# Half-time release of key buffers, and key block 4 behind all of own block 4

**Profiler page.** One profiled execution on the slowest core, in us unless ns is written; L12 is line 12 of the kernel. 1 busy time (PEld: TensorE's weight loads), 2 busy tenths in 40 slices (PEclk: granted clock), 3 DMA queues, 4 the chain that ended last, 5 costly groups with the idle time before them and its releaser, 6 DMA issues.

```text
span 889.0 us, 9390 instructions; the slowest of 8 cores (884.3 to 889.0 us)
## 1 busy us (share of the span) xinstructions
PE 747.4 (84%) x4094; PEld 400.7 (45%) x4094; DVE 191.7 (22%) x337; ACT 151.0 (17%) x256; POOL 2.1 (0%) x7
## 2 busy tenths in 40 slices
PE   4999999999998999999999898666766966666665
PEld 2656553746475888346545432111111411133454
DVE  4756534242325221511011200000000000000000
ACT  5524302131313222440001100000000100000000
POOL 0000000000000000000000000000000000000000
PEclk9999999999999999999999999999999999999999
DMA  8973959997989999999999999999999999999994
GB/s 274 334 268 123 319 171 324 342 345 243 322 286 319 347 339 351 334 340 346 342 334 344 338 343 337 344 337 344 339 343 338 342 344 339 338 344 343 335 341 136
DMA packets 39496, 281.65 MB, mean 317 GB/s; under 512 B 4384, under 2 KB 4640, under 8 KB 5536
## 3 DMA queue, kind: packets, MB, share of 16 engines
q1 hardware_dynamic: 39024, 278.70, 92.7%
q10 hardware_dynamic: 432, 2.36, 0.8%
HBM read 280.51 MB, written 0.52 MB: 316 GB/s over the span
## 4 chain that ended last, share of the span: by engine, by line
PE 55%; DMA 41%; DVE 1%; SPq 1%; ACT 1%; issue 1%; DVEq 0%
DMA ring<-w_stream 41%; PE acc L770 18%; PE key L836 5%; PE key L837 5%; PE key L838 5%; PE fold L930 3%; PE key L980 3%; PE key L996 3%; PE acc L767 2%; PE aux L910 1%; PE aux L911 1%; PE aux L912 1%; PE fold L785 1%; PE key L910 1%; PE aux L882 1%; SPq L687 1%
## 5 line engine op out<-in xcount | busy, mean ns | idle before, releaser
L770 PE MATMUL acc<-ring,hid 128*64 128x128 f32 (+2 forms) x1024 | 128.8, 393 | 67.5 <-DMA ring<-w_stream 65.4
L770 PE MATMUL acc<-ring,normT 128*64 128x512 f32 (+1 forms) x576 | 129.1, 583 | 47.9 <-DMA ring<-w_stream 47.9
L770 PEld LDWEIGHTS acc<-ring,hid 128*64 128x64 f32 x1024 | 64.4, 140 | 126.4 <-DMA ring<-w_stream 94.2
L770 PEld LDWEIGHTS acc<-ring,normT 128*64 128x64 f32 x576 | 37.7, 137 | 133.1 <-DMA ring<-w_stream 72.2
L770 PE MATMUL acc<-ring,h_ext 128*64 128x512 f32 x384 | 87.1, 597 | 0.0
L836 PE MATMUL key<-xg_hi,w_hi 128*128 128x512 f32 x192 | 78.3, 408 | 4.6 <-DVE ring_low L1468 4.6
L837 PE MATMUL key<-xg_lo,w_hi 128*128 128x512 f32 x192 | 76.6, 399 | 0.0
L838 PE MATMUL key<-xg_hi,ring_low 128*128 128x512 f32 x192 | 75.7, 394 | 0.0
L770 PEld LDWEIGHTS acc<-ring,h_ext 128*64 128x64 f32 x384 | 25.8, 136 | 52.9 <-issue 52.9
L1169 ACT ACTIVATE part<-acc 128x512 f32<-128x512 f32 (+1 forms) x17 | 9.9, 584 | 229.8 <-PE acc L770 229.8
L836 PEld LDWEIGHTS key<-xg_hi,w_hi 128*128 128x128 f32 x192 | 36.6, 191 | 22.0 <-issue 8.0
(11 more groups left out here) (236 smaller groups left out, 663.0 us busy)
## 6 DMA issues: line engine op xcount, KB each, us to landing
ring<-w_stream SPq DMA_DIRECT2D x255, 1024.0 KB, 32.7
x_raw<-x_all SPq DMA_DIRECT2D x4, 1024.0 KB, 14.3
x_nat<-x_rows SPq DMA_DIRECT2D x4, 1024.0 KB, 15.4
memg<-mem_all ACTq DMA_DIRECT2D x2, 1024.0 KB, 14.8
ring<-w_stream SPq DMA_DIRECT2D x2, 512.0 KB, 31.1
x_ext<-x_own SPq DMA_DIRECT2D x1, 608.0 KB, 21.3
masks<-tables SPq DMA_DIRECT2D x1, 434.0 KB, 22.4
dist<-tables SPq DMA_DIRECT2D x1, 256.0 KB, 21.3
```

What stands on the lines that cost most here:

```text
L770: ins = nc.tensor.matmul(bank[acc][e * TOK:(e + 1) * TOK, 0:half], src[:, k, :], w[:, e * half:(e + 1) * half], start=k == 0, stop=k == nk ...
```

**Old kernel.**

| what | value |
|---|---|
| median of 3 runs | 890.13 us (889.45 to 890.61) |
| the profiled execution | 890.82 us, span 889.0 us |
| busy share of the span | PE 84%, VectorE 22%, ScalarE 17% |
| DMA traffic | 281.65 MB, mean 317 GB/s |
| weight load, issue to landing | median 32.7 us |
| stretch 700 to 800 us | PE busy 64.0 us, DMA share 1.00, 342 GB/s |

**Computes.**

```python
h = rms_norm(x, norm_mix); z = h @ w_in
aq, ak, av, mqk, mv, mo, mi, mf, ga, gm = split_cols(z)
att = diff_attention(aq, ak, av, lam, slopes)      # causal, ALiBi; all 512 keys
hm = mlstm(mq, mk, mv, mi, mf)                     # mq, mk from silu(conv(mqk))
y = sigmoid(ga) * (att @ w_attn_br) + sigmoid(gm) * (hm @ w_mlstm_br)
x = x + y @ w_out
x = x + cross_attention(rms_norm(x), rms_norm(mem)) @ w_co
x = x + square(relu(rms_norm(x) @ w_up)) @ w_down
return rms_norm(x, norm_final)
```

**Patch.** Two places open at the half of key block 5 (with rows 0 and 1 of x loaded then) and two at its end, in place of three at the end; one more place opens at `w_split`, of which one of the two ends at `cq`. Key block 4 moves behind all eight units of own block 4, key block 2 ahead of the last unit of own block 1, and own block 6 gives six units, not five, to the stretch ahead of the mixing. `x_cut` 0 and 1 move ahead of those six. The score maps `wT` are packed without their empty part, mixed x has three buffers in place of four, and the second half of the memory's rows is loaded later, by a step of its own. The last group of each key block does the first bank's tiles first.

```diff
-LATER = {"x_sum0": 1, "mweight1": 3, "keys": 3, "w_split": 1, "mix3": 1, "mix7": 1, "mix11": 1, "mix15": 1, "memory": 1,
+LATER = {"x_sum0": 1, "mweight1": 3, "keys_half": 2, "keys": 2, "w_split": 2, "mix3": 1, "mix7": 1, "mix11": 1, "mix15": 1, "memory": 1,
          "branches": 2, "x1": 1, "cmix": 1}
-PASSING = {"x_sum0": (("own", "mbr", 1, 0),), "mweight1": (("own", "abr", 0, 0), ("own", "out", 1, 0)), "w_split": (("own", "abr", 1, 0),)}
+PASSING = {"x_sum0": (("own", "mbr", 1, 0),), "mweight1": (("own", "abr", 0, 0), ("own", "out", 1, 0)), "w_split": (("own", "abr", 1, 0), ("own", "cq", 0, 0)),
+           "keys": (None, ("own", "abr", 0, 0))}
...
-FRONT = [("own", 1, 0, 8), ("keys", 2), ("own", 2, 0, 8), ("own", 3, 0, 4), ("keys", 3), ("own", 3, 4, 8), ("own", 4, 0, 4), ("keys", 4),
-         ("own", 4, 4, 8), ("own", 5, 0, 8), ("keys", 5), ("own", 6, 0, 5)]
+FRONT = [("own", 1, 0, 7), ("keys", 2), ("own", 1, 7, 8), ("own", 2, 0, 8), ("own", 3, 0, 4), ("keys", 3), ("own", 3, 4, 8), ("own", 4, 0, 8), ("keys", 4),
+         ("own", 5, 0, 8), ("keys", 5), ("own", 6, 0, 6)]
...
+            if (step, numbers) == HALF_KEYS:
+                ends["keys_half"] = unit
...
+                if place == len(FRONT) - 1:
+                    self.add("x_cut", 0)
+                    self.add("x_cut", 1)
...
-                self.later += [("score", heads[0])] + [None] * (block < 5) + [("score", heads[1]), None, None] + [None] * (block < 5) + [("weight", block - 2)]
+                self.later += [None] * (block == 2) + [("score", heads[0])] + [None] * (block < 5) + [("score", heads[1]), None, None] + [None] * (block < 5) + [("weight", block - 2)]
+                if block == 5:
+                    self.slot()
         self.drain()
-        self.add("x_cut", 0)
-        self.add("x_cut", 1)
...
-        self.add("mem_load")
+        self.add("mem_load", 0)
 
         self.add("norms")
         self.later = [None, ("att",)]
-        self.own(FIRST["abr"] - 1, 5)
+        self.own(FIRST["abr"] - 1, 6)
         self.add("hm")
-        self.later += [("mem_sq", 0), None, ("mem_sum", 0), ("mem_sq", 1), None, ("mem_sum", 1), ("mem_gain", 0), ("mem_rs",), ("mem_gain", 1),
-                       ("mem_gain", 2), ("mem_nat",), ("mem_gain", 3)]
+        self.add("mem_load", 1)
+        self.later += [("mem_sq", 0), None, ("mem_sum", 0), ("mem_gain", 0), None, None, ("mem_sq", 1), None, ("mem_sum", 1), ("mem_rs",),
+                       ("mem_gain", 1), ("mem_nat",)]
...
-    part = [place(f"part{b}", [P, BLK]) for b in range(2)]
+    rp = region(4 * KB)
+    part = [place(f"part{b}", [P, BLK], rp + 2 * KB * b) for b in range(2)]
...
-    wT = place("wT", [P, NT, MIXES * TOK], rw)
-    wT_lo = place("wT_lo", [P, NT, MIXES * TOK], rw, F32R)
+    wT = place("wT", [P, SEEN_END], rw)
+    wT_lo = place("wT_lo", [P, SEEN_END], rw, F32R)
...
-    x_nat_hi = [place(f"x_nat_hi{b}", [P, NT, P], r1 + (32 + 2 * b) * KB, F32R) for b in range(2)]
-    wT_hi = place("wT_hi", [P, NT, MIXES * TOK], r1 + 36 * KB, F32R)
-    memg = place("memg", [P, KD, MEM], r1 + 32 * KB)
+    x_nat_hi = [place(f"x_nat_hi{b}", [P, NT, P], rw + (8 + 2 * b) * KB, F32R) for b in range(2)]
+    wT_hi = place("wT_hi", [P, SEEN_END], r1 + 48 * KB, F32R)
+    memg = place("memg", [P, KD, MEM], r1 + 48 * KB)
     mem_sq = place("mem_sq", [P, 8, MEM], r1 + 24 * KB)
-    hid = place("hid", [P, D_FF // P, TOK], r1 + 32 * KB)
+    hid = place("hid", [P, D_FF // P, TOK], r1 + 48 * KB)
...
-    mixed = [place(f"mixed{b}", [P, MIXES, TOK], r3 + 3 * KB * b) for b in range(4)]
+    mixed = [place(f"mixed{b}", [P, MIXES, TOK], start) for b, start in enumerate((r3, r3 + 3 * KB, rp))]
     ckT, cv = place("ckT", [P, CH, MEM], r3), place("cv", [P, MT, BLK], r3 + 4 * KB)
     cqT, coT = place("cqT", [P, CH, TOK], r3 + 8 * KB), place("coT", [P, CH, TOK], r3 + 9 * KB)
     c_diag = place("c_diag", [P, PAIRS, P], r3 + 10 * KB)
-    mem_ss = place("mem_ss", [P, 2, MEM], r3 + 11 * KB)
+    mem_ss = place("mem_ss", [P, 2, MEM], r3 + 6 * KB)
     relu = [place(f"relu{b}", [P, EIGHT, TOK], r3 + (11 + 2 * b) * KB) for b in range(2)]
-    late = [r2 + 8 * KB, r2 + 16 * KB, r2 + 24 * KB, r3 + 16 * KB, r0, r1 + 48 * KB, r1 + 56 * KB, r2, r1, r1 + 8 * KB,
+    late = [r2 + 8 * KB, r2 + 16 * KB, r2 + 24 * KB, r3 + 16 * KB, r1 + 32 * KB, r1 + 40 * KB, r0, r1 + 56 * KB, r2, r3 + 8 * KB, r1, r1 + 8 * KB,
...
-                    for c in ((0, 1), (2,), (3,))[slot - PLAN.opened["keys"]]:
-                        load(x_nat[c][:].rearrange("p t d -> p (t d)"), x_rows[c], nat_loaded[c])
+                    for c in ((2,), (3,))[slot - PLAN.opened["keys"]]:
+                        load_rows(c)
+                elif freed == "keys_half":
+
+                    sp.wait_ge(group_used, 5 * (GROUPS - 1) + GROUPS // 2)
+                    load_rows(slot - PLAN.opened["keys_half"])
...
+                    order = [(j, m) for j in range(GROUP) for m in range(2)]
+                    if (u, group) == (1, 8 // GROUP - 1):
+                        order.sort(key=lambda pair: pair[1])
+                    for j, m in order:
...
+                    (c,) = numbers
+                    if c == 0:
+                        read_out("aux1", ("mix", KD - 1))
+                    else:
+                        name, count = PLAN.last_in(PLAN.opened["keys"] + 1)
+                        act.wait_ge(unit_used if name is None else full[name], count)
+                    load(memg[:, 8 * c:8 * c + 8, :].rearrange("p k t -> p (k t)"), mem_all[c], mem_loaded[c])
...
+            def scale_maps(first):
+
+                for t in range(NT):
+                    src = bank["aux1"][:, t * P:(t + 1) * P].rearrange("p (e s j) -> p e s j", e=2, s=PARTS)[:, :, t:, :]
+                    dst = wT[:, packed(t, seen(t))].rearrange("p (s h j) -> p h s j", h=MIXES, j=SPAN)[:, first:first + 2, :, :]
+                    ins = ts(dst, src, rs_nat[:, t:t + 1], None, ALU.mult)
+                return ins
```

More of the change, by code:

```diff
@@ L76 @@
 BANK_COLS = MIXES * TOK // 2
+HALF_KEYS = ("key", (5, 0, 8 // GROUP - 1))
+SEEN_END = MIXES * SPAN * (1 + 2 + 3 + 4)
 OWN = (
@@ L168, in ring, with last_in @@
                     for slot, limit in zip(new, PASSING.get(stage, ())):
-                        until[slot] = starts[limit]
+                        if limit is not None:
+                            until[slot] = starts[limit]
                     self.opened[stage] = opened
                     opened += count
+    def last_in(self, slot):
+        unit = max(u for u, (s, _, _) in enumerate(self.slots) if s == slot)
+        return self.release[unit]
     def turn(self, bank):
@@ L616, in seen, with packed @@
         return slice(t * MIXES * SPAN, MIXES * TOK)
+    def packed(t, columns):
+        first = sum(MIXES * (TOK - SPAN * before) for before in range(t)) - seen(t).start
+        return slice(first + columns.start, first + columns.stop)
     def mixed_bank(name):
@@ L635, in load_x, with load_rows @@
                 load(x_raw[c][:].rearrange("p k t -> p (k t)"), x_all[c], x_loaded[c])
+            def load_rows(c):
+                load(x_nat[c][:].rearrange("p t d -> p (t d)"), x_rows[c], nat_loaded[c])
             for u in range(len(PLAN.units)):
@@ L829, in _ @@
                     place_of, _, low = low_parts(g)
-                    for j in range(GROUP):
+                    order = [(j, m) for j in range(GROUP) for m in range(2)]
+                    if (u, group) == (1, 8 // GROUP - 1):
+                        order.sort(key=lambda pair: pair[1])
+                    for j, m in order:
                         k = 8 * u + GROUP * group + j
                         pe.wait_ge(xg_ready, k + 1)
[L833 to L840, removed]
+                        of = j * 256 + m * P
+                        hi, lo = w_hi[g % (AHEAD + 1)][:, of:of + P], low[:, place_of.start + of:place_of.start + of + P]
+                        nc.tensor.matmul(bank[f"key{m}"][:], hi, xg_hi[:, k, :], start=k == 0, stop=False)
+                        nc.tensor.matmul(bank[f"key{m}"][:], hi, xg_lo[:, k, :], start=False, stop=False)
+                        ins = nc.tensor.matmul(bank[f"key{m}"][:], lo, xg_hi[:, k, :], start=False, stop=k == KD - 1)
+                        if k == KD - 1:
+                            ins.then_inc(full[f"key{m}"], 1)
                     if (u, group) != (1, 8 // GROUP - 1):
@@ L909, in _ @@
                             last = seen(t + 1).start >= first + BANK_COLS
-                            nc.tensor.matmul(dst, x_hi, wT_hi[:, t, columns], start=t == 0, stop=False, skip_group_check=True)
-                            nc.tensor.matmul(dst, x_hi, wT_lo[:, t, columns], start=False, stop=False, skip_group_check=True)
-                            ins = nc.tensor.matmul(dst, x_lo, wT_hi[:, t, columns], start=False, stop=last, skip_group_check=True)
```

(23 more changed lines are left out.)

**Estimate beforehand.** From about 500 us the weight stream was taken to set the time, so only DMA time won in the front counts: 6.8 us plus 1 for key block 2, 890.1 - 7.8 = 882.3, called 883 us, range 878 to 888.2.

**Outcome.** Faster: a run takes 0.57% less time than it did.

The changed kernel takes 884.5 us (884.22 and 884.79; runs in which cores had a lower granted clock are left out here and below), against 889.9 us before: a ratio of 0.9943, 95% interval 0.9923 to 0.9963. On a second chip the same pair gave 0.9945 (0.9922 to 0.9967). The prediction was 883 us, between 878 and 888.2.

The account below looks back on a forecast made before the run.

Parts of the forecast that it names:

- The 6.8 us: DMA time won in the front from the holes at key blocks 4 and 5: 9.9 - 3.1 = 6.8 us.
- The split between the two holes: Key block 4's hole was to shrink from 6.2 to about 1.7 us, block 5's from 3.7 to about 1.4.
- The half-time release: At key block 5, two rows of x and two weight loads start about 11 us earlier: 12 us of traffic.
- the one on key block 2: Key block 2 one unit earlier in the stream shortens the wait for its load by at most 3 us; counted as 1.
- The give-back: Some of the lead may be lost when the ring fills in the mixing stage; 882.3 us was therefore rounded to 883.
- The danger named: From 300 to 450 us, regrouped places and later memory load hold the stream up some 10 us: 892 us; slower 0.09.

**Why the prediction was right, and where it missed.**

The main cause: in the front, up to 272 us, the weight stream stands still less, and from there to 860 us it hardly stands still in either kernel, so its lead at 272 us is still there at 860 us. A hole is here the time in which the core's DMA engines stand empty, the length of a stretch times (1 - DMA share). In the mean of the cores all holes fell from 41.2 to 35.5 us, 5.7 us, and the time by 5.4 us, from 889.9 to 884.5 us. The two holes that the change acts on, at key blocks 4 and 5, fell from 5.9 to 2.4 us and from 3.6 to 0.4 us, 6.7 us together; the prediction had 6.8. Ahead of them, from 48 to 132 us, the holes grew by 1 us, from 29.4 to 30.4 us, which the prediction did not have.

That the numbers lie so close is in part luck. The 6.8 us were worked out from core 0, and on core 0 the two holes fell by 5.2 us only, from 9.9 to 4.7. The mean span of the cores fell by 7.5 us in the profiles, and on a second chip the holes fell by 7.1 us and the time by 4.5 us.

Point by point:

- That the time is won in the stream and not in TensorE's own work held. TensorE is busy 745 us, before 747, and 278.3 MB are loaded by 860 us against 276.0, which at 340 GB/s is a lead of 6.8 us.
- The split between the two holes was off and made up for itself: 1.7 us were forecast to stay at block 4 and 1.4 at block 5; 2.4 and 0.4 stayed in the mean, 4.1 and 0.6 on the core that the forecast was read from. The half-time release was to let two rows of x start 11 us earlier; on that core they start 7 us earlier, because block 5 itself ends 3 us later there.
- The step that missed is the one on key block 2: an earlier load of its first unit was counted as 1 us. With block 2 alone put back in its old place the kernel ran at 0.9941 of the time before, the change as a whole at 0.9945 on the same chip. That shows no gain, though a single us is within the intervals (0.9917 to 0.9966 and 0.9922 to 0.9967); the stream shows none either, with 78.3 MB loaded by 272 us with block 2 put back and 78.0 MB with the whole change. On cores 1, 4 and 7 block 2 waits 0.9 to 1.6 us less for its load and block 3 then 0.3 to 1.2 us longer; that one more load now stands between the release of block 2's places and block 3's first unit would explain it, but was not shown.
- The give-back that the prediction expected in the mixing stage did not come: the DMA shows no hole over 0.1 us on average between 272 and 355 us. On the first chip none is seen at the end either. On the second chip the changed kernel is 2.05 MB or 6.1 us ahead at 860 us, but its last loads leave 4.7 us of DMA time empty against 2.0, and the mean span of the cores falls by 2.8 us in the profiles and by 4.2 us over the timed runs (892.9 to 888.7 us).
- The danger named, regrouped places that hold up the stream between 300 and 450 us, is not there: the changed kernel has at most 0.3 us of holes between 300 and 460 us on either chip.

What the prediction did not say is that the two parts need each other; both were tried on the second chip, where the kernel before took 899.2 us and has holes of 5.3 and 3.4 us. With the half-time release alone taken away the kernel took 1.0006 of the time before: block 4's hole was still short (1.5 us), but block 5's grew to 8.0 us, and the 9.5 us of both are no less than the 8.7 before. With block 4 alone put back, its hole was 5.4 us again and block 5's was 0.1 us, and the runs took 899.9 to 901.0 us. The first result is explained by the holes. The second is explained only in part. The stream was 3 us ahead at 860 us, 1.5 of them went where the last loads thin out, and 1.0 us is left in the mean span of the trace (892.0 against 893.0 us); why the timed runs show nothing of it stays open. So holes shortened in the front were not enough there to move the end. The smaller parts of the change, such as the further place at `w_split` and the later load of the memory's rows, were in place in both of these runs, and the gain was gone; by themselves they were not tried.

The Trainium skill, HBM Reference, section "Specifications (TRN2)", puts the rate of a core at about 358 GB/s where both cores of a pair stream. The traces have somewhat less: 340 GB/s on one chip and 337 on the other between 460 and 860 us, with all eight cores streaming.

**What to carry to other kernels.**

Where a stream of weights sets the end and a ring of places feeds it, add up the DMA's empty time over the front, on all cores, and find the last stretch that has any. Here an earlier hole shortened without that one moved nothing (1.5 us in place of 5.3 at block 4, but 8.0 in place of 3.4 at block 5): the hole was shifted to the next full ring, as no release opened up there. The last hole shortened without the earlier one put the stream 1.0 MB ahead, but not the time. So try the parts singly and together before one of them is given the credit. Check such a lead in megabytes loaded by a late time, and then in the landing of the last load, not in the wait of one engine.

**What the hardware showed that was not expected.**

The parts of a load do not land together. At the end the DMA share falls over 10 us and more, as 0.88, 0.31, 0.06 in the stretches of 5 us from 875 to 890 us on the slowest core with key block 4 put back, while TensorE waits for the load to be whole. On that core the 16 parts of the last whole load land over 15.6 us. The spread grows while the stream runs without a hole: in the mean of the cores and loads it is 1.3 to 2.9 us between 272 and 300 us and 7.0 to 13.1 us between 800 and 850 us, in seven traces from both chips. The Trainium skill, DMA: Bandwidth & Descriptors, section "Why a DMA increments its semaphore by 16 and not by 1", says that a load runs on up to 16 engines which finish independently, and that only the full count means that all has landed; the fading share and the spread agree with it. That a late hole lets the slower parts catch up is not shown. On the second chip it would fit: the two kernels with a hole of 3.4 to 8.0 us at block 5 left 1.6 to 2.0 us of DMA time empty at the end, the three without one 2.6 to 4.7 us. On the first chip it does not: the kernel before, with its hole of 3.6 us, left 2.1 us and the changed one 1.8 us.

On core 0 of the kernel before, the last 64 matmuls took 5.40 us, and in the changed kernel 3.74 us on the same core. The end of that core in stretches, before and then after (length, busy of each engine, clock, DMA share, GB/s):

```profile
870.00:878.00 8.00, 4.50 (x76) 3.77 (x70) 0.00 (x0) 0.00 (x0) 0.00 (x0) 1.00 0.54 187
878.00:884.00 6.00, 5.38 (x64) 5.14 (x64) 0.51 (x2) 0.21 (x1) 0.00 (x0) 0.72 0.02 9
```

```profile
871.00:875.00 4.00, 3.71 (x64) 3.47 (x64) 0.24 (x1) 0.00 (x0) 0.00 (x0) 1.00 0.15 62
```

The granted clock was 0.72 over the 6 us from 878 us in the first and 1.00 over the 4 us from 871 us in the second, where 1.00 is the level of 2.4 GHz and a stretch below it was partly at 1.2; ahead of the drop the engine had been busy 4.50 of 8 us, waiting for the last loads. On that core it is 1.7 us of the span that came with the clock; for the slowest core it decides 0.2 us, as another core of that run has a span of 888.8 us against its 889.0.
